# Entry of a transformer-block kernel: x ahead of the weights, first unit's weights split chunk by chunk

## What was changed

- SP issues tile 0 of x's block 0 first, then quad 0's weights, then tile 1; in quads 1 to 3 both tiles of x go ahead of the weights. Block 0 has a semaphore per tile (`x0_landed`).
- ScalarE and VectorE do the first unit's w_hi and w_lo in four instructions per quad, one per chunk of 320, with counters `part_hi` and `part_lo`, and PE waits for each chunk by itself. hT now comes ahead of w_hi and w_lo: in quad 0 tile 0, then the weights, then tile 1; in quads 1 to 3 both tiles, then the weights.
- PE: 6 dummies instead of 4 and 6, tile 0's transposes, 7 dummies instead of 4. Tile 1's transposes of block 0 stand after chunk 1 of tile 0; block 1's after chunk 1 of tile 1 in quad 0; blocks 2 and 3's after chunk 1 of both tiles in quads 1 and 2.

```diff
@@ -367,6 +367,8 @@
         consts_ready, cols_ready = sem("consts_ready"), sem("cols_ready")
         rows0_landed, rows_landed = sem("rows0_landed"), sem("rows_landed")
         x_landed = [sem(f"x_landed{b}") for b in range(NB)]
+        x0_landed = [sem(f"x0_landed{tt}") for tt in range(TT)]
+        part_hi, part_lo = sem("part_hi"), sem("part_lo")
         mem_landed = [sem(f"mem_landed{tt}") for tt in range(TT)]
         small_landed = sem("small_landed")
         sq_done, ms_done, rstd_done = sem("sq_done"), sem("ms_done"), sem("rstd_done")
@@ -605,11 +607,17 @@
                 for c0, n, at, landed_at in ((B_COL, NST, 0, raw_landed), (C_COL, NST, NST, c_landed), (DT_COL, HEADS, 2 * NST, dt_landed)):
                     sp.dma_start(quad(raw, j, BCD)[:, :, at:at + n], w_ssd[:, 4 * j:4 * j + 4, c0:c0 + n]).then_inc(landed_at[j], 16)
 
-            for j in range(4):
+            def load_x(j, tt, landed_at):
+                at = slice(j * BLK, (j + 1) * BLK)
+                sp.dma_start(xt[:, tt, at], I["x"][0, tt * P:(tt + 1) * P, at]).then_inc(landed_at, 16)
+
+            load_x(0, 0, x0_landed[0])
+            load_bcd(0)
+            load_x(0, 1, x0_landed[1])
+            for j in range(1, 4):
+                for tt in range(TT):
+                    load_x(j, tt, x_landed[j])
                 load_bcd(j)
-                for tt in range(TT):
-                    at = slice(j * BLK, (j + 1) * BLK)
-                    sp.dma_start(xt[:, tt, at], I["x"][0, tt * P:(tt + 1) * P, at]).then_inc(x_landed[j], 16)
             load_halves(4 * (U_SSD + 1), w_ssd, XS_COL)
             load_up(4 * (U_SSD + 2), w_ssd, 0, BLK)
             with nc.sync.Fori(2, GROUPS + 1) as g1:
@@ -950,17 +958,21 @@
             def hi_bcd(j):
                 act.wait_ge(c_landed[j], 16)
                 act.wait_ge(dt_landed[j], 16)
-                hi(4 * U_SSD, landed(U_SSD), j, BCD, None, True)
+                act.wait_ge(raw_landed[j], landed(U_SSD))
+                for c in range(4):
+                    nc.scalar.activation(quad(w_hi, j, BCD)[:, c], quad(raw, j, BCD)[:, c], ACT.Copy).then_inc(hi_ready if c == 3 else part_hi, 1)
 
             load_rows(act, True)
             act.wait_ge(pool_own, 2)
             nc.scalar.activation(mx[:, 0:1], ones[:, 0:1], ACT.Copy)
-            for j in range(4):
+            act.wait_ge(cols_ready, 1)
+            h_hi(N_X, 0, "norm_pre", 0, None, (0,))
+            hi_bcd(0)
+            h_hi(N_X, 1, "norm_pre", 0, None, (0,))
+            for j in range(1, 4):
+                for tt in range(TT):
+                    h_hi(N_X, tt, "norm_pre", 0, None, (j,))
                 hi_bcd(j)
-                if j == 0:
-                    act.wait_ge(cols_ready, 1)
-                for tt in range(TT):
-                    h_hi(N_X, tt, "norm_pre", 0, None, (j,))
             tb = TB["ssd"]
 
             tb = TB["ssd"]
@@ -1331,10 +1343,18 @@
 
 
 
+                def part_ready(j, c):
+                    if c < 3:
+                        pe.wait_ge(part_lo, 3 * j + c + 1)
+                    else:
+                        pe.wait_ge(lo_ready, q + j + 1)
+
                 def products(j, tt, first=0, last=3, between={}):
                     wh, wl = quad(w_hi, j, n), quad(w_lo, j, n)
                     for c in range(4):
                         k = 4 * j + c
+                        if entry:
+                            part_ready(j, c)
                         for t in tt:
                             o = PB[2 * pair + t][:, 0:n]
                             h, l = (a[:, k, t * P:(t + 1) * P] for a in (hT_hi, hT_lo))
@@ -1367,14 +1387,13 @@
                     if by_quad:
                         split(0, j)
                     if entry and j == 0:
-                        pe.wait_ge(lo_ready, q + 1)
-                        products(0, (0,), between={1: inside[0]})
+                        products(0, (0,), between={1: inside[0][0]})
                         split(1, 0)
-                        products(0, (1,)).then_inc(quad_used, 1)
+                        products(0, (1,), between={1: inside[0][1]}).then_inc(quad_used, 1)
                         continue
                     if norm is not None:
                         split(1, j)
-                    if not by_tile:
+                    if not by_tile and not entry:
                         pe.wait_ge(lo_ready, q + j + 1)
                     ins = products(j, (1,) if by_tile else (0, 1), between=inside.get(j, {}))
                     ins.then_inc(quad_used, 1)
@@ -1497,11 +1516,13 @@
                         ins = nc.tensor.transpose(bank[:, c * P:(c + 1) * P], src[:, tt, k * P:(k + 1) * P], ident[:, :])
                     ins.then_inc(full, 1)
 
-            def turn_group(n, b):
-
-                for tt in range(TT):
+            def turn_group(n, b, tiles=range(TT)):
+
+                for tt in tiles:
                     bank, full, empty, uses = h_bank(n, tt, b)
-                    if n == N_X:
+                    if n == N_X and b == 0:
+                        pe.wait_ge(x0_landed[tt], 16)
+                    elif n == N_X:
                         pe.wait_ge(x_landed[b], 32)
                     else:
                         pe.wait_ge(mem_landed[tt], 32)
@@ -1536,10 +1557,9 @@
                 for _ in range(n):
                     nc.tensor.matmul(T[3][:, 0:P], ident[:, :], ident[:, :], start=True, stop=True)
 
-            warm(4)
+            warm(6)
             pe.wait_ge(rows0_landed, 16 * sum(r < FIRST_ROWS for _, _, r, _ in ROW_LOADS))
             nc.tensor.transpose(T[2][:, 0:FIRST_ROWS], rows[0:FIRST_ROWS, 0, :], ident[0:FIRST_ROWS, 0:FIRST_ROWS]).then_inc(tf[2], 1)
-            warm(6)
 
             def turn_other_rows():
                 pe.wait_ge(rows_landed, 16 * sum(r >= FIRST_ROWS for _, _, r, _ in ROW_LOADS))
@@ -1644,10 +1664,11 @@
                     half_unit(q, range(4), lambda j: (quad(w_hi, j, 2 * NST), quad(w_lo, j, 2 * NST)), 0, {1: late(back_xs)})
                     pe.wait_ge(proj_evac, g + (E_Z - 1))
                 else:
-                    turn_group(N_X, 0)
-                    warm(4)
+                    turn_group(N_X, 0, (0,))
+                    warm(7)
                     up(q, 0, BCD, None, None, (N_X, None),
-                       {0: lambda: turn_group(N_X, 1), **{j: {(0, 0): lambda b=j + 1: turn_group(N_X, b)} for j in (1, 2)}}, True)
+                       {0: (lambda: turn_group(N_X, 0, (1,)), lambda: turn_group(N_X, 1)),
+                        **{j: {1: lambda b=j + 1: turn_group(N_X, b)} for j in (1, 2)}}, True)
                 both_wide = lambda j: (wide(w_hi, j), wide(w_lo, j))
                 half_unit(q + 4, (0, 1), both_wide, 1, {0: late(scan)} if prev else {0: turn_other_rows})
                 if prev:
@@ -2155,10 +2176,22 @@
             V.tensor_copy(cols[:, 0:FIRST_ROWS], T[2][:, 0:FIRST_ROWS]).then_inc(te[2], 1)
             dve.wait_ge(te[2], 1)
             signal(cols_ready)
-            for j in range(4):
-                lo_unit(U_SSD, BCD, (j,))
+            def lo_bcd(j):
+                for c in range(4):
+                    if c < 3:
+                        dve.wait_ge(part_hi, 3 * j + c + 1)
+                    else:
+                        dve.wait_ge(hi_ready, 4 * U_SSD + j + 1)
+                    V.tensor_tensor(quad(w_lo, j, BCD)[:, c], quad(raw, j, BCD)[:, c], quad(w_hi, j, BCD)[:, c].bitcast(F32), ALU.subtract)\
+                        .then_inc(lo_ready if c == 3 else part_lo, 1)
+
+            h_lo(N_X, 0, "norm_pre", 0, (0,))
+            lo_bcd(0)
+            h_lo(N_X, 1, "norm_pre", 0, (0,))
+            for j in range(1, 4):
                 for tt in range(TT):
                     h_lo(N_X, tt, "norm_pre", 0, (j,))
+                lo_bcd(j)
 
             def other_cols():
                 dve.wait_ge(tf[2], TB["params"][2] + 1)
```

More of the change, by code:

```diff
@@ L957, in _ @@
             nc.scalar.activation(mx[:, 0:1], ones[:, 0:1], ACT.Copy)
-            for j in range(4):
-                hi_bcd(j)
-                if j == 0:
-                    act.wait_ge(cols_ready, 1)
+            act.wait_ge(cols_ready, 1)
[3 more added lines that the diff above has]
+            for j in range(1, 4):
                 for tt in range(TT):
                     h_hi(N_X, tt, "norm_pre", 0, None, (j,))
+                hi_bcd(j)
             tb = TB["ssd"]
```

## The computation

```
def _rmsnorm(x, g):
    xf = x.astype(jnp.float32)
    y = xf * lax.rsqrt(jnp.mean(xf * xf, axis=-1, keepdims=True) + RMS_EPS)
    return (y * g.astype(jnp.float32)).astype(x.dtype)

def _ssd_mixer(h, w_in, conv_w, conv_b, dt_bias, a_log, d_skip, norm_g, w_out):
    proj = h @ w_in
    z, xbc, dt = jnp.split(proj, [SSD_D_INNER, SSD_D_INNER + SSD_CONV_DIM], axis=-1)
```

## Where the time went without the edit

| | |
|---|---|
| median of 3 runs | 2646.73 us |
| the profiled execution | 2646.47 us |
| its span | 2644.8 us |
| PE busy (matmul) | 2627.6 us, 99% |
| VectorE busy | 1800.3 us, 68% |
| ScalarE busy | 1325.3 us, 50% |
| POOL busy | 243.9 us, 9% |
| DMA | 508.13 MB, mean 192 GB/s |
| chain that ended last | PE 96%, VectorE 2%, ScalarE 1% |

### One profiled run, no edit

One profiled execution on the slowest core, in us unless ns is written; L12 is line 12 of the kernel. 1 busy time (PEld: TensorE's weight loads), 2 busy tenths in 40 slices (PEclk: granted clock), 3 DMA queues, 4 the chain that ended last, 5 costly groups with the idle time before them and its releaser, 6 DMA issues.

```text
span 2644.8 us, 38671 instructions
## 1 busy us (share of the span) xinstructions
PE 2627.6 (99%) x14178; PEld 2245.1 (85%) x14178; DVE 1800.3 (68%) x2273; ACT 1325.3 (50%) x1655; POOL 243.9 (9%) x289
## 2 busy tenths in 40 slices
PE   9999999999999999999999999999999999999998
PEld 8888888888888888888888888888888888888887
DVE  6988888855767676767644576765566767676444
ACT  6555554544766555554544464444465454544443
POOL 2433333300000000000000010210000000000000
PEclk9999999999999999999999999999999999999999
DMA  8666666575455555555555475455555555555552
GB/s 248 197 196 217 210 203 213 196 265 194 144 178 188 191 188 192 184 191 185 211 196 191 165 238 183 149 172 202 180 176 190 190 190 190 190 190 208 192 196 103
DMA packets 257451, 508.13 MB, mean 192 GB/s; under 512 B 17190, under 2 KB 113674, under 8 KB 237152
## 3 DMA queue, kind: packets, MB, share of 16 engines
q1 hardware_dynamic: 248880, 476.81, 53.7%
q0 software_dynamic: 8256, 29.75, 3.2%
q10 hardware_dynamic: 240, 0.56, 0.1%
HBM read 499.12 MB, written 4.28 MB: 190 GB/s over the span
## 4 chain that ended last, share of the span: by engine, by line
PE 96%; DVE 2%; ACT 1%; issue 1%; DMA 0%; POOL 0%; SPq 0%; POOLq 0%; ACTq 0%; DVEq 0%
PE PB L1396 14%; PE T L1396 14%; PE T L1755 12%; PE PB L1755 11%; PE PB L1589 10%; PE T L1758 6%; PE PB L1758 6%; PE PB L1592 5%; PE PB L1341 4%; PE PB L1343 4%; PE PB L1342 4%; PE T L1627 1%; PE T L1688 1%; DVE hT L2022 1%; DVE w_lo L1993 0%
## 5 line engine op out<-in xcount | busy, mean ns | idle before, releaser
L1993 DVE TENSOR_TENSOR w_lo<-raw,w_hi 128x2048 fp32r<-128x2048 f32 (+3 forms) x468 | 1046.6, 2243 | 554.2 <-ACT w_hi L839 552.4
L839 ACT ACTIVATE w_hi<-raw 128x2048 fp32r<-128x2048 f32 (+3 forms) x468 | 868.8, 1858 | 872.1 <-PE T L1396 383.7
L1755 PE MATMUL T<-hT,w_hi 128*128 128x512 f32 x1408 | 489.7, 391 | 0.0
L1755 PE MATMUL PB<-hT,w_hi 128*128 128x512 f32 x1280 | 444.6, 391 | 0.0
L1758 PE MATMUL T<-hT,w_lo 128*128 128x256 f32 x1408 | 394.3, 280 | 0.0
L1589 PE MATMUL PB<-hT,w_hi 128*128 128x512 f32 x1184 | 376.1, 399 | 0.0
L1758 PE MATMUL PB<-hT,w_lo 128*128 128x256 f32 x1280 | 358.4, 280 | 0.0
L1755 PEld LDWEIGHTS T<-hT,w_hi 128*128 128x128 f32 x1408 | 263.4, 187 | 58.0
L1396 PE MATMUL PB<-w_hi,hT 128*128 128x512 f32 x1120 | 304.6, 390 | 1.5 <-DVE w_lo L1993 1.5
L1396 PE MATMUL T<-w_hi,hT 128*128 128x512 f32 x1120 | 302.6, 391 | 0.0
L1755 PEld LDWEIGHTS PB<-hT,w_hi 128*128 128x128 f32 x1280 | 239.4, 187 | 52.5
(11 more groups left out here) (324 smaller groups left out, 2547.1 us busy)
## 6 DMA issues: line engine op xcount, KB each, us to landing
raw<-in_ffn_w_up_dram SPq DMA_DIRECT2D x88, 1024.0 KB, 5.0
raw<-in_w_up_dram SPq DMA_DIRECT2D x88, 1024.0 KB, 5.1
raw<-in_ssd_w_in_dram SPq DMA_DIRECT2D x64, 1024.0 KB, 5.4
raw<-in_ffn_w_down_dram SPq DMA_DIRECT2D x44, 1024.0 KB, 4.8
raw<-in_w_down_dram SPq DMA_DIRECT2D x44, 1024.0 KB, 4.8
raw<-in_w_in_dram SPq DMA_DIRECT2D x40, 1024.0 KB, 5.1
raw<-in_ssd_w_out_dram SPq DMA_DIRECT2D x32, 1024.0 KB, 4.9
raw<-in_ssd_w_in_dram SPq DMA_DIRECT2D x64, 256.0 KB, 3.8
```

What stands on the lines that cost most here:

```text
L839: nc.scalar.activation(dst, src, ACT.Copy).then_inc(hi_ready, 1)
L1755: ins = nc.tensor.matmul(banks[f][:, :], wh[:, c, s], both, start=(k == 0), stop=False)
L1993: V.tensor_tensor(dst, src, h.bitcast(F32), ALU.subtract).then_inc(lo_ready, 1)
```

## On the chip

Run time stayed within half a per cent, up by 0.23%.

| | before | changed |
|---|---|---|
| median of 11 runs, side by side | 2646.11 us | 2652.59 us |
| ratio, 95% interval | | 1.0023 (1.0014 to 1.0033) |
| profiled execution | 2646.47 us | 2652.46 us |
| its span | 2644.8 us | 2650.8 us |

What follows compares the result with a forecast made beforehand. PE, 96% of the chain, was taken as the bound, with the next x block's chain setting the quad period. -1.81 (lead) + 2.28 + 3.70 (two periods) + 0.41 (stall) = +4.58 us gave 2651.3 us, range 2648.0 to 2653.8.

Steps and rivals of the forecast that it cites:

- S0: Start of the first product in quad 0: 9.13 us forecast, 3.18 us earlier than before.
- S0': Start of tile 1's product in quad 0: 13.08 us forecast, taking the high clock level.
- The lead at tile 1: Tile 1's start in quad 0, taken as 14.89 us before the change, comes 1.81 us earlier.
- S1: Start of quad 1: 18.64 us forecast, 0.47 later than 18.17.
- The rival of the kept lead: In the loop, PE's own 4.46 us releases a quad, so tile 1's lead stays: 2644.9 us; chance 0.07.
- The period of 6.44: Loop over quads: transposes behind 12 matmuls and w_lo's chunk behind hT make each period 6.44 us instead of 4.59, twice.
- U: Start of the second unit's first matmul: 35.52 us forecast, 4.58 later than 30.94.
- S3: Start of quad 3: 31.52 us forecast, 4.17 us later.
- Behind U: Second unit's quad 1 has 1.9 us of slack, 0.7 used: no new stall, at most another microsecond.
- The level of the clock: TensorE in quad 0 was taken at its high level; the low level there would add 1.4 us.
- PE falls back to the low level in the loop: Rival: idling about 2 of each 6.4 us lowers the level, quads take 8.7 us: 2659 us, slower; chance 0.10.
- The first rival: Low level through quad 0: second unit at 36.90 us, 2652.4 to 2652.7 us, slower by over 0.2%; chance 0.22.

Runs made afterwards that it cites:

- two edits that undo its terms: Changed kernel with, separately, blocks 2 and 3's transposes back behind three matmuls of quads 1 and 2 (1.0014), or weights before hT in quads 1 to 3 (1.0015).
- transposes early: Changed kernel with only the transposes of blocks 2 and 3 back behind three matmuls of quads 1 and 2: 2649.55 us, 1.0014 of the kernel before.
- whole instructions: Changed kernel with w_hi and w_lo of the first unit in one instruction per quad again: 2655.79 us in one run.

## Afterwards

### Why the prediction was right, and where not

- *S0 and S0'*: 9.13 and 13.08 forecast, 9.12 and 13.07 measured, but two errors cancel, and that is luck. The row transpose came at 5.24, not 4.74, held by the last of the gain's rows. That load took 3.8 us to land where it had taken 3.1, as the lines below show; in the sum this cost stood at nothing. Against it, the four transposes of x ran at the high level (0.66 us). In eight of the twelve profiles with this start those took 1.1 us and S0 is 9.5 to 9.8, so 0.4 to 0.6 us is the start-up's spread.

```profile
big<-in_norm_mem_dram ACTq DMA_DIRECT2D x1, 8.0 KB, 3.1
big<-in_norm_mem_dram ACTq DMA_DIRECT2D x1, 8.0 KB, 3.8
```

- *The lead at tile 1*, "1.81 earlier than before", rests on the misread row: it is 2.79. The sum comes out right all the same, because its terms -1.81 and +2.28 both hang on that row and add up to S1's 0.47 (measured 0.40). The rival of the kept lead was priced 1 us too low for the same reason.
- *S1*, "the whole lead is gone": 18.64 forecast, 18.57 measured. *The period of 6.44*: 6.36 in quad 2, and 6.34 to 6.36 in all later profiles of a quad without a spell. The two edits that undo its terms gave 5.03 and 5.91 as worked out, so the chain from the transposes over ScalarE and VectorE is shown to set it.
- *U behind S3*: 4.00 forecast, 3.90 measured. The stall for the second unit's w_lo is there: 0.31 us between the starts (3.90 against 3.59) instead of 0.41; PE's row, which counts from a modelled end, gives 0.15 of it as idle. *Behind U* nothing new of size: the unit's quad 1 is 5.84 later, U 5.73.
- *The level of the clock* is the step that was wrong, though the range held. The sum had +4.58 at U, measured 5.73. Quad 1 took 7.84 instead of 6.44, 1.40 more, and three small terms gave 0.25 back. The rival "PE falls back to the low level in the loop" got 0.10 and a price of 8 us more, as if the low level would last through the loop. Its argument against rested on a gap of 0.4 us, and the gap ahead of quad 1 was 2.60. The spell came in all three profiles of the change, for 3.4 us in one quad, and cost 1.0 to 1.5. So its chance was far too low and its price far too high. "This is just inside the same" failed for that term: with it the sum is 6.0, over 5.3. One of the prediction's own signs of being wrong, matmuls 0.27 us apart after 18 us, was there.
- *The first rival* (low level through quad 0, U = 36.90, 2652.4 to 2652.7) has the measured U and time, 36.67 and 2652.59, almost exactly. That is coincidence: in quad 0 the matmuls stood 0.15 us apart, and the low level came in quad 1.
- *The Trainium skill's* advice in "VectorE: DVE Perf Modes", section on the TRN2 errata (a fixed latency per instruction speaks against small tiles) holds for VectorE's time in direction: four pieces take 1.69 us against 1.49 for one. The estimate of 1.96 from its formula fits four lone pieces (0.49 each), but back to back they took less, and the measurement decides. Yet the split gained 3.6 us: only the first piece was on the path.
- *Loads, costed at nothing*: right in the change for the second unit's weights, which ScalarE wants only at 32.3. Wrong for the gain's rows, as above, and as a statement about the order: the big load did become later, and PE waited 2.6 us for it where the loop was fast.

### What to carry to other kernels

An earlier start is worth nothing if the next stage's input is not made earlier too: work the period of a pipelined loop out as the sum of one chain (position of the transposes inside the quad, hand-over, ScalarE, VectorE), and look at what each reordering adds to that sum in every turn. Splitting a tile helps exactly as far as its first piece stands at the end of such a chain. Put work for the next stage into the idle time of this one; the same idle time, left empty, went with a spell at TensorE's low level in five of six profiles here. And check which matmuls a row stands for, by counting them against the order of the code, before taking its start as that of a stage.

### What the runs showed of the hardware that was not expected

- TensorE fell to its low level (granted clock 0.5 in whole microseconds of the spell) around the end of a gap: between 0.4 us before PE resumed and 1.1 us after it. The gap was 2.15 to 2.61 us long ahead of quad 1, with 2.9 of the 5 us before 18 us busy. This came in five of six profiles with such gaps (the one with transposes early kept 1.00), and one quad later in the version with whole instructions, whose 3.73 us ahead of quad 1 brought none. It came in none of the seven profiles, the kernel before among them, whose gaps from tile 1 of quad 0 to quad 3 were filled or under 0.7 us. What decides in one execution stays open.
- While the first matmuls of quad 0 of the kernel before ran 0.27 us apart, the granted clock read 1.00; the level at the start can only be read from the distances.
- POOL issues 19 small loads here (not 17, as one expectation has it). A load of 1 MB took 8.8 us to land with the small loads on POOL's queue released by x block 2 at 16.5 us, and 9.9 to 12.2 in eleven profiles in which the new order released them some 3 us earlier. Releasing them by x block 3 took it to 7.7 and 9.9. An 8 KB load at the start took 3.1 us before and 3.7 to 4.0 with x's tile 0 first on SP's queue.
